# A fused two-block layer on one core: the first eight experts asked for early, down weights in paired rows, routing by replacing

**Profiler page.** How to read it: one execution, slowest core, us unless ns; L and a number is a source line. 1 busy time by engine, 2 the same in 40 slices (tenths; PEclk the granted TensorE clock), 3 DMA queues, 4 the chain that set the end, 5 groups by cost and what they waited for, 6 DMA issues and landing times.

```text
span 2072.4 us, 27468 instructions
## 1 busy us (share of the span) xinstructions
PE 1764.2 (85%) x10378; PEld 840.8 (41%) x10378; DVE 963.9 (47%) x2030; ACT 479.0 (23%) x1177; POOL 288.6 (14%) x286
## 2 busy tenths in 40 slices
PE   7999787666688898759967999999999999999997
PEld 6888454111145454208853333332333232233322
DVE  4654778788546875654443223322222232223222
ACT  1110444334335433533211011110111011011101
POOL 1000343434332443420000000000000000000000
PEclk9999899666689998869978999999999999999999
DMA  9981999999989999998205999999999999999997
GB/s 387 380 343 56 397 421 421 421 421 421 421 364 421 415 420 390 365 394 336 82 1 222 417 417 419 418 417 418 419 417 417 418 418 417 417 419 417 417 418 317
DMA packets 123430, 772.68 MB, mean 373 GB/s; under 512 B 12148, under 2 KB 12404, under 8 KB 46040
## 3 DMA queue, kind: packets, MB, share of 16 engines
q1 hardware_dynamic: 85792, 500.51, 59.2%
q0 software_dynamic: 36864, 268.45, 31.6%
q10 hardware_dynamic: 696, 2.66, 0.4%
HBM read 770.53 MB, written 1.05 MB: 372 GB/s over the span
## 4 chain that ended last, share of the span: by engine, by line
PE 40%; DMA 31%; SPq 12%; DVE 9%; ACT 4%; issue 3%; POOL 0%; ACTq 0%; DVEq 0%; POOLq 0%
DMA ring<-in_w_gate_up 16%; DMA ring<-in_expert_uv,arena 15%; SPq L613 12%; PE psum L2177 6%; PE psum L1800 6%; PE psum L2205 5%; PE psum L1663 4%; PE psum L1900 2%; PE psum L1767 2%; DVE ring L1229 2%; PE psum L1731 1%; PE psum L1839 1%; PE psum L2217 1%; PE psum L2084 1%; PE psum L1835 1%
## 5 line engine op out<-in xcount | busy, mean ns | idle before, releaser
L2177 PE MATMUL psum<-ring,arena 128*64 128x512 f32 x2048 | 461.9, 597 | 32.5 <-DMA ring<-in_w_gate_up 30.8
L1800 PE MATMUL psum<-ring,arena 64*64 64x512 f32 x2048 | 344.5, 760 | 165.6 <-ACT arena L803 165.2
L1229 DVE CUSTOM_DVE_ANT_0 ring<-ring,arena 128x1024 f32<-128x1024 f32 x256 | 311.4, 1224 | 165.8 <-DMA ring<-in_expert_uv,arena 162.9
L680 POOL DMA_INDIRECT ring<-in_expert_uv,arena x256 | 278.4, 1087 | 616.0 <-PE psum L1800 402.2
L2177 PEld LDWEIGHTS psum<-ring,arena 128*64 128x64 f32 x2048 | 138.0, 136 | 352.0 <-issue 251.0
L2205 PE MATMUL psum<-ring,arena 128*64 128x512 f32 x1024 | 226.8, 595 | 3.1
L1608 DVE TENSOR_SCALAR arena<-psum 128x512 f32<-128x512 f32 x32 | 22.1, 692 | 408.5 <-PE psum L2177 408.5
L1800 PEld LDWEIGHTS psum<-ring,arena 64*64 64x64 f32 x2048 | 64.0, 154 | 365.0 <-ACT arena L803 345.5
L962 ACT ACTIVATE arena<-arena 128x512 f32<-128x512 f32 x32 | 20.2, 630 | 773.9 <-DVE arena L1608 773.9
L2205 PEld LDWEIGHTS psum<-ring,arena 128*64 128x64 f32 x1024 | 73.1, 137 | 136.2 <-issue 136.2
L794 ACT ACTIVATE arena<-arena 128x1 f32<-128x1 f32 x256 | 51.6, 202 | 306.6 <-DVE arena L1229 306.3
(11 more groups left out here) (350 smaller groups left out, 1692.2 us busy)
## 6 DMA issues: line engine op xcount, KB each, us to landing
ring<-in_w_gate_up SPq DMA_DIRECT2D x256, 1024.0 KB, 20.8
ring<-in_w_down SPq DMA_DIRECT2D x128, 1024.0 KB, 23.9
ring<-in_stream SPq DMA_DIRECT2D x91, 1024.0 KB, 10.4
ring<-in_expert_uv,arena POOLq DMA_INDIRECT x256, 12.8
mats<-in_mats ACTq DMA_DIRECT2D x1, 1152.0 KB
xres<-in_x SPq DMA_DIRECT2D x2, 512.0 KB, 4.2
arena<-in_rows ACTq DMA_DIRECT2D x2, 512.0 KB, 6.0
out<-xres SPq DMA_DIRECT2D x2, 512.0 KB, 3.1
```

The source lines that it names most:

```text
L680: pool.indirect_dma_start(ring[:, G_SLOTS[b], :], None, expert_uv, bass.IndirectOffsetOnAxis(peer_i[:, tt, k:k + 1], 0)).then_inc(row_in[b ...
L1229: dve.tensor_tensor_reduce(u, u, h2[tt], 1.0, 0.0, ALU.mult, ALU.add, peer_h[:, tt, k:k + 1]).then_inc(dot_done, 1)
L1800: last = pe.matmul(psum[o:o + 64, 6 * tt + h, :], diag[rows, c % 4, :], rows_of[b][rows, 1, h * 512:(h + 1) * 512], start=(k == 0), stop=( ...
L2177: last = pe.matmul(psum[CAP * h:CAP * h + CAP, gu, :], x, w[:, at:at + 512], start=False, stop=(kt == GU_CHUNKS - 1), skip_group_check=True)
```

**Timings so far.**

| what | value |
|---|---|
| median of 3 runs | 2072.4 us (2071.88 to 2081.25) |
| the profiled execution, its own time | 2074.3 us, span 2072.4 us |
| TensorE busy | 1764.2 us (85%) |
| VectorE, ScalarE, GpSimd busy | 963.9, 479.0, 288.6 us |
| read from memory | 770.53 MB, 372 GB/s over the span |
| chain that ended last | TensorE 40%, DMA 31%, DMA queue of SyncE 12%, VectorE 9% |
| first selection step of head 0 (VectorE) | begins at 187.06 us |
| first expert matmul | begins at 1119.04 us |

**Computes.**

```python
# PEER: per token and head (8), the best 16 of 16384 experts, each a row pair u, v of 1024
scores = q_halves @ sub_keys            # 2 halves x 128 keys per head
top16 of each half; cand = s1[:, None] + s2[None, :]      # 16 x 16
top16 of cand -> expert number 128 * key1 + key2, gate = softmax
x += sum_k gate_k * gelu(h2 . u_k) * v_k                  # all heads
x = rmsnorm(x, g_final)
...                                      # RWKV time mix and MoBA attention, added to x
h = rms_norm(x, norm2_g) * (1 + scale2) + shift2
logits = h @ w_router + b_router         # 32 experts
top_val, top_idx = top_k(logits, 4); weights = softmax(top_val)
y = sum_k weights_k * (act(h @ w_gate_up[e_k] + b) @ w_down[e_k] + b_down)
```

**Change tried.** Head 0 of tile 0 gives out its first eight numbers as soon as its first eight ranks are known; the other eight follow after the remaining gating products of tile 1. Its queries and scores are made in two halves. Head 1 is selected in pieces behind the first dots. The down weights of an expert are loaded so that each partition holds two neighbouring rows, and the transposes of the activations take every second column to match. The marks of the picked experts are made by replacing the four best logits and comparing, per tile, with three of the five counting matmuls moved ahead or merged; the logits' matmuls start column block by column block. The two norms between the blocks are fused: the second's deviation is worked out from the unscaled rows.

```diff
+IDX_AT = {0: 1, TOPK // 2: 2, **{c: g + 2 for c, g in GROUP_AT.items() if c}}
+FIRST_HALF = 11
+PIECES_BY = [min(2 * c + 2, PIECES) + max(0, c + 1 - SELECT_AT) for c in range(PICKS)]
-BLOCKS_AT = {1: (0, 1, 2, 3), 2: (5, 6, 7, 8), ...
+BLOCKS_AT = {1: (0, 1, 2, 3), 2: (7, 8, 9, 10), ...
-SECOND_AT, TURN_AT = 1, 3
+SECOND_AT, TURN_AT = 4, 5
...
-                            src = w_down[e, q * 2 * P:(q + 1) * 2 * P, :].rearrange("(k p) c -> p k c", p=P)
-                            dst = slot(n).rearrange("p (k c) -> p k c", k=2)
+                            src = w_down[e, q * 2 * P:(q + 1) * 2 * P, :].rearrange("(p k) c -> p (k c)", k=2)
+                            dst = slot(n)
...
-                if c in GROUP_AT:
-                    pool.wait_ge(idx_ready, GROUP_AT[c] + 1)
+                if c in IDX_AT:
+                    pool.wait_ge(idx_ready, IDX_AT[c])
...
                 step(nh, lambda i: dve.max_index(fin_p[:, i, lo], fin_s[:, i, lo], cand[:, i, :]))
+                if g == 0:
+                    yield from numbers(lo)
...
-                norm(tt, xn3[tt], xres[:, tt, :])
-                ordered(scaled(tt, xres[:, tt, :], xres[:, tt, :]))
+                dve.tensor_tensor_reduce(xn3[tt], x, x, 1.0 / D, EPS, ALU.mult, ALU.add, one(0)).then_inc(ms_ready, 1)
...
+                ordered(dve.max(top8[:, tt, :], lg[:, tt, :]))
+                ordered(dve.memset(top8[:, tt, TOPE:], LOWEST))
+                ordered(dve.match_replace(picks[:, tt, :], top8[:, tt, :], lg[:, tt, :], LOWEST))
+                dve.tensor_tensor(picks[:, tt, :], picks[:, tt, :], lg[:, tt, :], ALU.is_lt).then_inc(picks_ready, 1)
...
-            for _ in range(5):
+            for _ in range(FIRST_HALF):
                 next(own)
             gated(1, range(4, KD))
             for _ in own:
                 pass
-            for g in range(1, N_OWN):
-                for _ in selection(g):
-                    pass
...
-            for k in range(TOPE):
-                ordered(picked(k))
-                ordered(dve.tensor_tensor(picks, picks, eqe, ALU.add))
...
-            for i in range(4):
+            for i in range(3):
                 query_block(0, i)
-            key_scores(0)
+            first_scores(0)
+            query_block(0, 3)
+            first_scores(1)
             branches(1, range(4, KD))
             mixed_out(1)
...
-                pe.wait_ge(hT_ready[3], KD * (tt + 1))
                 for k in range(KD):
+                    pe.wait_ge(hT_ready[3], KD * tt + k + 1)
...
-                        last = pe.transpose(psum[:, 4, j * P:(j + 1) * P], ag[:, j * P:(j + 1) * P], ident[:])
+                        at = j // 2 * 2 * P + j % 2
+                        last = pe.transpose(psum[:, 4, j * P:(j + 1) * P], ag[:, at:at + 2 * P - 1:2], ident[:])
```

More of the change, by code:

```diff
@@ L276, in build @@
         brow_r = sb("brow_r", [P, NE])
-        stat = sb("stat", [P, 8])
+        stat = sb("stat", [P, 16])
+        picks = sb("picks", [P, TT, NE])
         AR = 20480
@@ L413, in build @@
         eqe = area(m0 + 64, TT, NE)
-        picks = area(m0 + 128, TT, NE)
         wts = area(m0 + 192, TT, NE)
         rank = area(m0 + 256, TT, NE + 1)
[L417 to L421, removed]
+        wsum = area(m0 + 392, 2, TT)
         most = area(m0 + 452, 1)
@@ L424, in build @@
         mx = gsm[:, 0:2, :]
+        top8 = peer_g[:, 0, 48:48 + 8 * TT].rearrange("p (a b) -> p a b", a=TT)
         pl = peer_g[:, 0, 0:4 * NC].rearrange("p (a b) -> p a b", a=4)
@@ L698, in _, with deviation @@
             norms = [0]
-            def deviation(tt):
+            def deviation(tt, to=2):
                 norms[0] += 1
                 act.wait_ge(ms_ready, norms[0])
-                act.activation(stat[:, 2 + tt:3 + tt], stat[:, tt:tt + 1], ACT.Sqrt).then_inc(std_ready, 1)
+                act.activation(stat[:, to + tt:to + tt + 1], stat[:, tt:tt + 1], ACT.Sqrt).then_inc(std_ready, 1)
             def tile_turned(n, dst, tt, banks, scale=None, bias=None):
@@ L769, in queries_kept, with first_queries_kept, first_scores_kept @@
                 m, tt = UNITS[u]
-                act.wait_ge(q_mm, u + 1)
+                act.wait_ge(q_mm, u + 2)
                 if m >= 2:
-                    act.wait_ge(s_mm, UNIT[m - 2, tt] + 1)
+                    act.wait_ge(s_mm, UNIT[m - 2, tt] + 2)
                 act.copy(qT[m % 2][:, :, tt * P:(tt + 1) * P],
-                         psum[:, 2 + u % 2 if u else 0, :].rearrange("p (c t) -> p c t", c=4)).then_inc(q_out, 1)
+                         psum[:, 2 + u % 2, :].rearrange("p (c t) -> p c t", c=4)).then_inc(q_out, 1)
             def scores_kept(u):
                 m, tt = UNITS[u]
-                act.wait_ge(s_mm, u + 1)
+                act.wait_ge(s_mm, u + 2)
                 act.copy(S[:, tt, 4 * m:4 * m + 4, :],
                          psum[:, 6 + u % 2, :].rearrange("p (a c) -> p a c", a=4)).then_inc(s_out, 1)
+            def first_queries_kept(h):
+                act.wait_ge(q_mm, h + 1)
+                act.copy(qT[0][:, 2 * h:2 * h + 2, 0:P], psum[:, h, 0:2 * P].rearrange("p (c t) -> p c t", c=2)
+                         ).then_inc(q_out, 1)
+            def first_scores_kept(h):
+                act.wait_ge(s_mm, h + 1)
+                act.copy(S[:, 0, 2 * h:2 * h + 2, :],
+                         psum[:, 6 + h, 0:2 * NK].rearrange("p (a c) -> p a c", a=2)).then_inc(s_out, 1)
             def gate_exp(g):
@@ L836, in mixer @@
                 deviation(tt)
-                deviation(tt)
+                deviation(tt, 14)
                 yield "turn"
@@ L923, in _ @@
             tile_turned(1, h2T, 0, (6, 7))
-            queries_kept(0)
-            scores_kept(0)
+            for h in range(2):
+                first_queries_kept(h)
+                first_scores_kept(h)
             act.wait_ge(m_ready, TT * KD)
             act.dma_start(gfin, rowsd[:, D:2 * D].to_broadcast([P, D])).then_inc(loaded_rows, 16)
-            for g in range(N_OWN):
-                gate_exp(g)
+            gate_exp(0)
             first = [started(attention(0)), started(mixer(0))]
@@ L940, in _ @@
                     scores_kept(SCORES_KEPT_AT[c])
-                g, piece = (c - 1 - SELECT_AT) // PIECES + N_OWN, (c - 1 - SELECT_AT) % PIECES
-                if N_OWN <= g < len(GROUPS) and piece == EXP_PIECE:
-                    gate_exp(g)
+                for n in range(PIECES_BY[c - 2] if c > 1 else 0, PIECES_BY[c - 1] if c else 0):
+                    if n % PIECES == EXP_PIECE and n // PIECES + 1 < len(GROUPS):
+                        gate_exp(n // PIECES + 1)
                 up_to(c + ACT_LAG, first)
@@ L948, in _ @@
             act.wait_ge(wexp_in, 1)
-            act.activation(w4, w4, ACT.Exp).then_inc(wexp_out, 1)
+            act.activation(eqe, eqe, ACT.Exp).then_inc(wexp_out, 1)
             def front(f):
@@ L1138, in selection @@
                 tt, head, nh = GROUPS[g]
-                dve.wait_ge(s_out, UNIT[head // PAIR, tt] + 1)
+                dve.wait_ge(s_out, UNIT[head // PAIR, tt] + 2 if head >= PAIR or tt else head + 1)
                 def score(i):
@@ L1164, in selection, with numbers, at_place, key_there @@
                 lo, hi = slice(0, 8), slice(8, 16)
+                at = slice(head * TOPK, (head + nh) * TOPK)
+                g3 = peer_g[:, tt, at].rearrange("p (h k) -> p h k", h=nh)
+                def numbers(ranks):
+                    per = ranks.stop - ranks.start
+                    nk = nh * per
+                    flat_p = fin_p[:, 0, ranks] if nh == 1 else fin_p[:, 0:nh, :].rearrange("p h k -> p (h k)")
+                    to = slice(at.start + ranks.start, at.start + ranks.start + nk)
+                    if ranks.start == 0:
+                        ordered(dve.tensor_copy(top_f[:, 0:nh], top_i[:, 0:nh]))
+                    ordered(dve.tensor_scalar(pos_u[:, 0, 0:nk], flat_p, 4, None, ALU.logical_shift_right))
+                    ordered(dve.tensor_scalar(pos_u[:, 1, 0:nk], flat_p, 15, None, ALU.bitwise_and))
+                    ordered(dve.tensor_copy(pos_f[:, :, 0:nk], pos_u[:, :, 0:nk]))
+                    yield
+                    eqn = eq[:, 0:nk, :]
+                    e4 = eqn.rearrange("p (h k) a -> p h k a", h=nh)
+                    def at_place(half):
+                        sh = [P, nk, TOPK]
+                        return dve.tensor_tensor(eqn, pos_f[:, half, 0:nk].unsqueeze(2).to_broadcast(sh),
+                                                 iota16[:].unsqueeze(1).to_broadcast(sh), ALU.is_equal)
+                    def key_there(half):
+                        sh = [P, nh, per, TOPK]
+                        return dve.tensor_tensor(e4, e4, top_f[:, 0:nh, half, :].unsqueeze(2).to_broadcast(sh), ALU.mult)
+                    ordered(at_place(0))
+                    ordered(key_there(0))
+                    yield
+                    ordered(dve.tensor_reduce(sel_f[:, 0, 0:nk], eqn, AX_X, ALU.add))
```

(102 more changed lines are left out.)

14 lines of the change are left out of this document (5 added, 9 removed).

**Forecast.** Idle DMA engines around 200 and 1,100 us, then the expert weight stream at 417 to 419 GB/s, were taken to set the time. 2072.4 - 6.5 (first experts) - 6.3 (routing, norms) - 7 (down rows) = 2052.6; predicted 2053 us, range 2045 to 2063.

**After the run.** Faster: a run takes 1.2% less time than it did.

The changed kernel takes 2048.24 us (median of 4 runs, 2045.68 to 2056.59) against 2073.35 us before (median of 4, 2071.88 to 2081.25): ratio 0.9884, 95% interval 0.9855 to 0.9912, so 18 to 30 us faster. The forecast was 2053 us, range 2045 to 2063.

The account below looks back on a forecast made before the run.

Parts of the forecast that it names:

- Down rows in pairs: Expert weight stream: down loads in 8 KB instead of 4 KB rows save 0.23 us per expert, about 7 us over 32.
- Routing: Logits to first token gather about 4 us shorter, router matmuls begun column by column 1.5 us; 6.3 us with the norms' 0.8.
- Fused norms: The two norms between the blocks, fused, save about 0.8 us, counted within the 6.3 us.
- The start of the picks: First experts: numbers ten us sooner, TensorE's 5.93 us wait and a little DMA idle go, 6.5 us, and the lead lasts.
- The way to the other side: Head 1's selection and tile 1's norm starve gathers by ten us, transposes slow each expert: 2085 us; slower given 0.03.

**Why the prediction was right.**

**The main cause.** The change took time out of the three places where whatever is saved reaches the end, and each was run by itself: longer rows for the down weights 9.5 us (2064.78 against 2074.04), the shorter routing 7.5 us (2066.21), the sooner start of the picks 7.1 us (2067.78), by the ratios of the runs. The sum is 24.1 us, and the whole change measured 24.1 by the ratio too, 25.1 by the medians (2073.35 to 2048.24). Forecast were 19.8 us. The traces bear out the three sources and most of the size: 9.0 us less from the first expert matmul to the last down matmuls, 5.1 less for the routing, and gather 192 of the 256 gathers of experts 8.2 us sooner, 22.3 together (19.5 with the 5.4 us that were left of the 8.2 at the first expert matmul).

**Down rows in pairs: right mechanism, size too small.** It was forecast that 8 KB rows cost the DMA engines less than 4 KB rows and that TensorE's 28.12 us per expert would not catch the gain: 0.23 us per expert, 7 us in all. Measured: an expert takes 29.83 us instead of 30.12, 0.29 us less. This is the term that was furthest off, 7 us forecast and 9.5 measured. It was read from rates rounded to whole GB/s (421 for gathers, 418 for the mix), which give 0.21 us per expert, and the 0.23 that was written gives 7.4 us over 32 experts, not 7; the stream then ran at 422. That the rows are the cause is shown by cutting the gate and up rows in two: 1,024 rows more per expert made it 30.72 us, 0.60 more, and the kernel 23 us slower (2095.63). The page "DMA: Bandwidth & Descriptors" of the Trainium skill (Bandwidth, Why small descriptors are slow) puts a fixed cost of about 3 cycles on each packet and holds packing worth it only up to 256 B. With the page's 850 MHz fabric that is an estimate of 3.5 ns per row on one of 16 engines. The runs give 0.59 ns per row over all 16, which is 9.4 ns on one. The measurement decides: the cost per row is there, it is larger, and a third of the stream in 4 KB rows costs 1% of its rate.

**Routing: right in sum, with a loss that was not foreseen.** Four microseconds were forecast between the logits and the first token gather and 1.5 for the router's matmuls. With the routing alone changed, the way from the last norm to the logits went from 9.82 to 7.76 us and from the logits to the token gather from 7.72 to 3.37, 2.1 and 4.35 us less. The way from there to the first expert matmul, which the sum left as it was, grew from 6.71 to 8.06 us: the 12 bias matmuls in it took 2.00 us instead of 1.10, at a granted clock of 0.68 (1104 to 1108 us) against 1.00 before (1115.5 to 1118). So the whole way went from 24.25 to 19.19 us, 5.1 less where 5.5 were forecast, and the end moved with it: 935.5 us from there to the last down matmuls, 936.3 before. The loads stand still (1 GB/s between 1036 and 1088 us before) until the first chunk is used, so each microsecond counts, although TensorE paces the first experts. The kernel's time moved by 7.5 us, with an interval of 4 to 11; the trace accounts for 5.9 of them, the 5.1 and the 0.8 behind.

**Fused norms: right in sign, too small to see.** Forecast were 0.8 us. In the changed kernel the way from the first sum of squares of tile 1 to its transposes went from 6.26 to 5.83 us, 0.4. They were not run alone.

**The start of the picks: right in what releases the first row, short in what it is worth.** Forecast was that the 5.93 us wait of TensorE before the first weighted row goes, with "a little of the DMA idle", 6.5 us together. That row came at 207.98 instead of 214.48, right behind the output projection, and the part made alone took 7.1 us off. But the sum took the wait of TensorE for the gain, and more of the gain is in the DMA engines. From 190 to 205 us their shares in steps of 5 us were 0.38, 0.99 and 1.00 instead of 0.00, 0.33 and 0.30, by estimate 8.7 us of transfer time gained. With this part made alone gather 16 went out 9.5 us sooner and gather 192 8.2 us. The lead did not last as forecast: 5.4 us were left at the first expert matmul of that trace. That 6.5 us were forecast and 7.1 measured is in part luck, a gain put too small and a loss left out.

Taking the two halves apart shows that the first weighted row is not the measure. With head 1 behind the dots and all sixteen numbers together it still came 5.3 us sooner (209.18), yet gather 192 gained only 3.2 us and the kernel took 2073.39 us against 2074.04, no gain that can be told. With eight numbers ahead and head 1 before the first dot the first gather went out 11.4 us sooner (190.19), gather 192 gained 3.6 us and the kernel took 2070.36 us against 2073.01. Each half gives a part: an early row is worth more if VectorE is free to use it and so to free its slot (gather 8 at 212.21 instead of 217.13), and VectorE free early is worth more if the rows are there (212.21 instead of 214.09).

**The way to the other side did not come.** The prediction named gathers starved by ten microseconds and strided transposes that slow each expert by a third of a microsecond. VectorE did take the norm of tile 1 in between (about 5 us), hidden behind the query blocks on TensorE. The transposes take 308 ns instead of 286, and an expert paced by TensorE 28.21 us instead of 28.12; ten experts instead of seven run at that pace, the rest at that of the loads.

**What stays open.** The intervals of the single parts are some 3.5 us wide to each side, so their sum is uncertain by about 6 us, and that nothing was given back between the parts is not shown. Between gathers 208 and 224 the eight profiled executions took either 43.7 to 44.6 us or 47.4 to 48.3, with and without the changed start and the changed routing. The granted clock goes with it: 0.89 to 0.96 in the four short ones and 0.82 to 0.84 in the four long ones, for the same TensorE work. First a long one (the kernel before), then a short one (all gate and up rows cut in two, the same code up to there), each with start and end, length, busy us and number for PE, PEld, DVE, ACT and POOL, granted clock as a share of full speed, DMA share and GB/s:

```profile
781.46:829.60 48.14, 41.96 (x483) 22.14 (x479) 27.74 (x53) 13.89 (x49) 16.35 (x17) 0.82 0.96 386
```

```profile
781.08:824.83 43.75, 36.38 (x479) 19.02 (x475) 27.85 (x55) 13.89 (x49) 16.60 (x16) 0.96 1.01 416
```

Why the clock was lower in some executions was not found.

**What to carry to other kernels.**

Where a stream of loads sets the pace, count its rows as well as its bytes: a layout with twice the bytes per row costs one change of index in what reads it, and gave 1% of the stream here. In the gaps in which the DMA engines stand still with a full ring, every microsecond of small work on the path to the first freed slot is a microsecond at the end, however little it looks beside the matmuls. When a start is brought forward, follow it to the release of the buffer: asking early and having the consumer free early each gave a part of the lead here, 3.6 and 3.2 us alone and 8.2 together at gather 192, and only both together gave the kernel a gain well clear of the noise (7.1 us).

**What the runs showed that was not expected.**

- A row of a load costs 0.59 ns over all 16 engines on top of its bytes, the same for 4 KB against 8 KB rows in both directions (0.30 us for 512 rows, 0.60 us for 1,024).
- The same code between 1040 and 1080 us ran with a granted clock of 0.58 in one execution and 0.71 to 0.74 in seven others, with TensorE busy 22 to 28 of the 40 us and waiting on VectorE and ScalarE in between; about 4 us of the profiled execution's time hang on it.
- The picks 208 to 224 have two durations about 4 us apart, whatever the code before them, and the longer one goes with the lower granted clock (0.82 to 0.84 against 0.89 to 0.96).
- Behind the 5.93 us wait of the kernel before, the first eight weighting matmuls took 1.98 us instead of 1.09, at a granted clock of 0.60 from 210 to 215 us. Without the wait they took 1.09 us from the first pick on.
